# A 32-column strip as native fp32 in four column groups, and no clock-keeping matmuls between the context's strips

**Profiler page.** How to read it: one execution, slowest core, us unless ns; L and a number is a source line. 1 busy time by engine, 2 the same in 40 slices (tenths; PEclk the granted TensorE clock), 3 DMA queues, 4 the chain that set the end, 5 groups by cost and what they waited for, 6 DMA issues and landing times.

```text
span 1768.7 us, 23519 instructions
## 1 busy us (share of the span) xinstructions
PE 1723.8 (97%) x8305; PEld 1403.4 (79%) x8305; DVE 1106.3 (63%) x1920; ACT 644.9 (36%) x935; POOL 76.0 (4%) x63
## 2 busy tenths in 40 slices
PE   5999999999999999999999999999999999999998
PEld 2788888888778867887888888888757888888887
DVE  6777677655655655559969973469586453434343
ACT  3442222233246563244222343442365342323231
POOL 2000000011000000200000000200000200000002
PEclk8999999999999999999999999999999999999999
DMA  8776566333323202536666532453400233333331
GB/s 277 221 230 198 183 190 216 114 101 94 98 75 101 84 1 60 157 117 204 193 208 197 160 99 82 141 170 96 84 1 25 72 107 95 96 95 102 88 95 48
DMA packets 361484, 219.97 MB, mean 124 GB/s; under 512 B 11576, under 2 KB 358724, under 8 KB 361412
## 3 DMA queue, kind: packets, MB, share of 16 engines
q1 hardware_dynamic: 361412, 219.03, 41.6%
HBM read 216.91 MB, written 2.11 MB: 124 GB/s over the span
## 4 chain that ended last, share of the span: by engine, by line
PE 92%; DVE 4%; ACT 1%; issue 1%; DMA 1%; SPq 1%; DVEq 0%; ACTq 0%
PE bank L642 26%; PE bank L643 26%; PE bank L644 26%; PE bank L672 2%; PE bank L673 2%; PE bank L676 2%; PE bank L773 1%; PE bank L762 1%; PE bank L832 1%; DVE GACC L1411 1%; PE bank L930 1%; PE bank L694 1%; PE bank L984 1%; PE bank L807 1%; DMA GBUF<-in_w_ada 1%
## 5 line engine op out<-in xcount | busy, mean ns | idle before, releaser
L642 PE MATMUL bank<-H_HI,W_HI 128*128 128x512 f32 x1304 | 508.4, 390 | 1.4 <-DVE W_LO L1387 1.2
L643 PE MATMUL bank<-H_LO,W_HI 128*128 128x512 f32 x1304 | 507.4, 389 | 0.0
L644 PE MATMUL bank<-H_HI,W_LO 128*128 128x512 f32 x1304 | 507.4, 389 | 0.0
L1082 ACT ACTIVATE W_HI<-RAW 128x1024 fp32r<-128x1024 f32 x279 | 293.4, 1055 | 478.5 <-PE bank L644 455.7
L1387 DVE TENSOR_TENSOR W_LO<-RAW,W_HI 128x1024 fp32r<-128x1024 f32 x282 | 345.6, 1226 | 86.4 <-ACT W_HI L1082 76.5
L642 PE MATMUL bank<-A_HI,W_HI 128*128 128x512 f32 x736 | 287.1, 390 | 0.0
L642 PEld LDWEIGHTS bank<-H_HI,W_HI 128*128 128x128 f32 x1304 | 244.1, 187 | 54.1 <-issue 2.9
L644 PE MATMUL bank<-A_HI,W_LO 128*128 128x512 f32 x736 | 286.4, 389 | 0.0
L643 PE MATMUL bank<-A_LO,W_HI 128*128 128x512 f32 x736 | 286.4, 389 | 0.0
L644 PEld LDWEIGHTS bank<-H_HI,W_LO 128*128 128x128 f32 x1304 | 244.1, 187 | 51.7
L643 PEld LDWEIGHTS bank<-H_LO,W_HI 128*128 128x128 f32 x1304 | 244.2, 187 | 51.4 <-issue 0.2
(11 more groups left out here) (263 smaller groups left out, 1558.0 us busy)
## 6 DMA issues: line engine op xcount, KB each, us to landing
RAW<-in_ffn_w SPq DMA_DIRECT2D x120, 512.0 KB, 4.8
GBUF<-in_w_ada SPq DMA_DIRECT2D x33, 1024.0 KB, 6.6
RAW<-in_mlp_w SPq DMA_DIRECT2D x64, 512.0 KB, 4.0
RAW<-in_w_in SPq DMA_DIRECT2D x57, 512.0 KB, 3.8
GBUF<-in_ada_w SPq DMA_DIRECT2D x24, 1024.0 KB, 6.8
RAW<-in_w_out SPq DMA_DIRECT2D x16, 512.0 KB, 3.9
RAW<-in_ffn_w SPq DMA_DIRECT2D x16, 384.0 KB, 3.5
RAW<-in_w_branch SPq DMA_DIRECT2D x8, 512.0 KB, 3.8
```

The lines of the kernel that those rows point to most:

```text
L642: pe.matmul(dst, w_hi, x_hi, start=first and i == 0, stop=False)
L643: pe.matmul(dst, w_hi, x_lo, start=False, stop=False)
L644: mm = pe.matmul(dst, w_lo, x_hi, start=False, stop=last and i == len(blocks) - 1)
L1082: act.activation(strip_of(W_HI, slot), strip_of(RAW, slot), ACT.Copy).then_inc(hi_ready, 1)
```

**Starting point.**

| | before |
|---|---|
| median time | 1770.7 us |
| the profiled execution: time / span | 1770.72 us / 1768.7 us |
| mean granted TensorE clock | 0.996 |
| PE busy | 1723.8 us, 97%, 8305 matmul records |
| DVE busy | 1106.3 us, 63% |
| ACT busy | 644.9 us, 36% |
| chain that ended last | PE 92%, DVE 4%, ACT 1%, issue 1%, DMA 1%, SPq 1% |

**Reference program.**

```python
def hybrid_mixer(h, ...):                       # first block, h is 512 x 1024
    proj = jnp.einsum('bsd,dn->bsn', h, w_in)
    c_q, c_kv, k_rope, conv_in, gate_logits = jnp.split(proj, [i1, i2, i3, i4], axis=-1)   # 256, 128, 32, 1536, 2048
    ...
    k_rope = apply_rope(rms_norm(k_rope, k_norm_rope), cos, sin)

def second_block(x, c, ctx, c_ctx, ...):        # ctx is 256 x 1024
    hn_ctx = modulate_2(rms_norm_2(h_ctx, norm1_g[i]), mods_c[0], mods_c[1])
    kv = (hn_ctx @ w_in[i][:, KV_START:]).reshape(b, n_ctx, 2, N_NA_HEADS, NA_HEAD_DIM)
    ...
    hn_lat = modulate_2(rms_norm_2(h_lat, norm1_g[i]), sh1, sc1)
    uf, uc, q, k, v = split_heads(hn_lat @ w_in[i])
```

**Patch.** The strip with the keys' rope part reads the fp32 weights in RAW as loaded, and the input's two parts as fp32: 16 products instead of 24, chunk k going to column group k mod 4 (PSUM partitions 32g to 32g+31). The four partial sums are copied out together, and the matmul that turned the 32 rows to token order now also adds them, against SUM32 (four stacked identities of 32). The load that overwrites this strip's RAW slot waits until the strip is done. The splits into W_HI and W_LO of that slot stay. In the second block `stat` and `spread` no longer issue their 16 clock-keeping matmuls.

```diff
-        KRF = sb("KRF", [DR, S], over=where["QTOK"])
+        KRF = sb("KRF", [P, S], over=where["QTOK"])
...
-                load_strips(u, 4, lambda m: w_in[:, :, i3 + part * CW + m * P:i3 + part * CW + (m + 1) * P])
+                for m in range(4):
+                    if part == 0 and m == 3:
+                        sp.wait_ge(strip_done, U_LATENT + RING + RING)
+                    load_strip(u + m, m, w_in[:, :, i3 + part * CW + m * P:i3 + part * CW + (m + 1) * P])
...
+            def narrow_strip(u, slot, hi, lo):
+
+                wait_strip(u)
+                for half in range(2):
+                    for i, x in enumerate((hi, lo)):
+                        for g in range(4):
+                            k = 4 * half + g
+                            mm = pe.matmul(bank[slot][DR * g:DR * g + DR, :], RAW[:, slot * STRIP + k * DR:slot * STRIP + (k + 1) * DR],
+                                           chunk(x, k).bitcast(F32), start=half + i == 0, stop=half + i == 2)
+                mm.then_inc(strip_done, 1)
...
-                strip(U_LATENT + 3, (U_LATENT + 3) % RING, H_HI, H_LO, cols=DR)
+                narrow_strip(U_LATENT + 3, (U_LATENT + 3) % RING, H_HI, H_LO)
...
-                    mm = pe.transpose(bank[6][:, t * DR:(t + 1) * DR], KRF[:, t * P:(t + 1) * P], IDENT[0:DR, 0:DR])
+                    mm = pe.matmul(bank[6][:, t * DR:(t + 1) * DR], KRF[:, t * P:(t + 1) * P], SUM32[:, :], start=True, stop=True)
...
-                stat()
+                stat(warm=0)
                 strip(U_CTX + 4, U_CTX % RING, C_HI, C_LO, n=CTX)
-                spread()
+                spread(warm=0)
...
-                    cols = DR if j == 3 else P
                     dve.tensor_copy((CQT[:, 0:S], CQT[:, S:2 * S], CKVT[:, :], KRF[:, :])[j],
-                                    bank[(U_LATENT + j) % RING][0:cols, :]).then_inc(bank_free, 1)
+                                    bank[(U_LATENT + j) % RING][:, :]).then_inc(bank_free, 1)
```

**Forecast.** TensorE was taken to bound both places, the chain of waits running through its matmuls for 92% of the span. The sum was 1770.7 - 2.0 + 0.4 - 2.8 = 1766.3 us, range 1764.6 to 1769.0.

**After the run.** The kernel needs nearly the same time, 0.18% less.

The changed kernel takes 1767.97 us (median of 16 runs, 1766.15 to 1769.85) against 1770.70 us before (median of 16, 1770.06 to 1772.45): ratio 0.9982, 95% interval 0.9975 to 0.9989, so 2.7 us less. Forecast were 1766.3 us, in a range of 1764.6 to 1769.0. The profiled execution took 1766.78 us and has a span of 1764.7 us, 4.0 us under that of before; its mean granted clock is 0.994 (0.996 before). It is the fifth fastest of the 16, 1.2 us under their median, while the profiled execution of before (1770.72 us) is a middling one; a trace shows one execution, not the median.

What follows compares the result with a forecast made beforehand.

Steps and rivals of the forecast that it cites:

- The strip's matmuls: Keys' rope part: 16 native fp32 products shared by four column groups take 3.5 us instead of 5.54, saving 2.0.
- The rival: Keys' rope part: groups overlap only in pairs, 7.0 us; context keeps only 1 us; time 1771.6 us; no separate chance given.
- The turning by four full-depth products: Turning the keys' rope result: eight records of fp32 products where four records stood, adding 0.4 us.
- the weights of the fourth convolution strip are loaded later: Later load of the fourth convolution strip: some 15 us to land, and nothing waits for it.
- The context: Second block: removing three bursts frees TensorE 3.68 us earlier, the next projection's norm 1.89 us earlier; gain taken as 2.8.
- The step that was off: Whole kernel: savings of 2.0 and 2.8 us and the added 0.4 applied in full to 1770.7, giving 1766.3 us.

**Why the prediction was right on the path and 1.7 us too low at the end.**

The kernel took 1768.0 us where 1766.3 were forecast, inside the range of 1764.6 to 1769.0; the gain was 2.7 us instead of 4.4. It is within 0.2% of the time before, which had a chance of 0.35, while a larger gain had 0.62.

**Main cause of the measured outcome.** TensorE's queue is the path, and the change took work from it in two places: the narrow strip of the keys' rope part, and three bursts of clock-keeping matmuls between the context's strips. From the changed strip's start to the closing statistic the trace of the kernel before has 1323.16 us and that of the changed kernel 1319.06: 4.1 us less. Of these the strip with its turning gives 1.6 us (709.39 us instead of 710.99 from it to the main norm's first statistic) and the context 2.5 (252.67 instead of 255.20 from there to the next norm's). Each part done alone shows the same in its trace, 1.6 and 2.4. Two more pairs of traces, old and changed kernel with the same extra clock-keeping matmuls in both, give 3.6 and 3.8 us in all. The median gain is 2.7 us, with a 95% interval of 1.9 to 4.4.

**The strip's matmuls: right.** Forecast were 3.5 us instead of 5.54, because four column groups of 32 run at once; measured 3.57. Eight records took 0.86 to 0.88 us from start to start, the time of one product alone. The Trainium skill, page "TensorEngine Tiling (Array Packing)", section "Theoretical Speedup", puts the gain of a dimension of 32 or less at up to 4 times; by that the trace agrees, with 3.9 times (16 products of 0.86 us in 3.57 us). The rival, that a product's second record holds back the next group's so that only pairs overlap (7.0 us), is refuted by the same rows, and with the context's gain above the 1 us that it was left, so is its time of 1771.6 us.

**The turning by four full-depth products: right.** Plus 0.4 was forecast, from 0.36 to 0.81 us measured. That the weights of the fourth convolution strip are loaded later cost nothing: the strip's 1.6 us are all there at the main norm.

**The context: right mechanism, its term 0.3 to 0.8 too large.** The forecast had the three bursts (3.68 us) off TensorE's queue, the norm only 1.89 us earlier, and the gain between the two, at 2.8. Measured were 1.78 us from the statistic to the spread, and 2.0 to 2.5 us in all (2.53, 2.41, 2.24 and 2.03 in four pairs of traces). The chain of the changed kernel shows why it is not more: from the spread on it goes over VectorE's norm and weight splits, and TensorE waits 0.65 us for weights at the main projection's first matmul. With the last burst (1.8 us) put back the path grew by only 0.67 us, so 1.1 us of it had been free.

**The step that was off: the sum was subtracted from the median in full.** The forecast went "1770.7 - 2.0 + 0.4 - 2.8 = 1766.3", that is, every microsecond cut from the path was to arrive at the end. 4.4 were forecast, 3.6 to 4.1 cut, and 2.7 arrived, so of the 1.7 us missing 0.3 to 0.8 are the cut that was too small and 0.9 to 1.4 lie between path and median. This second part is not clear of the noise for the whole change, as the interval of the gain reaches to 4.4. It is just clear of it for the strip's part alone: 1.6 to 1.8 us shorter on the path, median 1770.9 us beside 1771.0, by its interval at most 1.4 us less. The context's part alone was 2.4 us shorter on the path, and 1769.3 us beside 1771.0, with an interval that holds 2.4. The measured time is inside the range because the range reaches 2.7 us above the forecast; the sum itself was 1.7 us off.

**Where the rest went: open.** Shown is that single executions lose time in three places. The first is the closing stage. In the profiled execution of the changed kernel the clock fell to half 2.2 us into it, and VectorE's last copy came 1.3 us later than in the kernel before; 0.66 us remained of this at the end. The second is the stores behind that copy: 5.0 to 5.1 us in eight traces, 4.4 in the changed kernel's and 6.2 in that with the strip alone, which lost 1.6 of its 1.8 us by the copy and the stores together. The third is the end of the first attention, where TensorE waits 1.4 and 0.9 us for a softmax: there the clock fell in two of the six traces with the new strip and in none of the four with the old one (one in each group has the clock held there), at about 1.4 us each (4.77 us of work took 6.12). The Trainium skill, page "TensorE: Matmul & The Clock Gate", section "What's actually happening", says that the point at which the clock rises at a kernel's start varies between runs of one kernel. No run here compares the rise. The traces show such a variation for the fall: in seven kernels with the same closing stage it came 2.2, 3.1, 3.6, 7.4, 7.7, 8.6 and 8.9 us after the closing statistic's start. One of the early three (3.6) is a kernel with the old strip and all its clock-keeping matmuls. The clock also goes with the time inside the changed kernel: its seven fastest executions have a mean granted clock of 0.995, the nine others, 1.8 us slower on average, 0.993.

Not shown is that these losses make the gap between path and median. With six clock-keeping matmuls in the closing stage of both the old and the changed kernel their medians were 2.8 us apart, and with fourteen at the end of the first attention of both again 2.8, but 3.5 by their spans; neither is clear of 3.8 us, and both holds together were not run. Ten traces cannot tell two in six from none in four. That the removed clock-keeping matmuls cost it is unlikely: the strip's part alone, where all of them are in place, has the larger gap (1.7 us), the context's part alone the smaller (0.7).

**What to carry to other kernels.**

Count what a change takes from the path between two fixed starts in the traces, and do it in more than one pair of them. When the gain is a few tenths of a per cent, a median of 11 or 16 executions cannot confirm it to the microsecond: here 3.6 to 4.1 us on the path stood beside 2.7 us in the median, with an interval of 1.9 to 4.4. Look at where the traced execution stands among the others before its time is compared. A narrow product of 32 output columns belongs in all four column groups, even as native fp32, if its partial sums can be added in a matmul that has to be done anyway. Clock-keeping matmuls between strips that keep TensorE busy cost what they last, but only as far as the next step does not wait for another engine: of 3.68 us of them 2.0 to 2.5 came back.

**What the runs showed of the hardware.**

Four native fp32 products of 512 columns in four column groups took the time of one (0.86 us), though each is two records. The clock's fall is not repeated from one execution to the next at the same place: at the end of the first attention it was 1.00 in eight traces and 0.57 and 0.58 in two, over a stretch of 4 us, and in seven traces with the same closing stage the fall came between 2.2 and 8.9 us into it. The last stores of the output took 5.0 to 5.1 us in eight traces, and 4.4 and 6.2 in two. Filling a wait with clock-keeping matmuls was no gain: 14 in waits of 2.3 us together cost 1.0 to 1.3 us from strip to close, as they ran past the end of the waits.
